# Gate vectors of a two-block transformer kernel as rows through DRAM instead of through TensorE

## The edit

The diagonals, the twelve matmuls and the twelve copies are removed, with their PSUM bank turns. VectorE copies each gate column into a tile `gates`; ScalarE's queue stores it to a DRAM tensor, one 4-byte element at a time in feature order, and later, after the store's semaphore, reads it back broadcast to all 128 partitions (512 KB into SBUF). Stores 0, 1, 3 and 4 are issued in the gate and up phase of the feed-forwards (before the group named), with loads some groups or stages later; store 2 is before the last retention projection; store 5 and its load are issued back to back after the last weight split of `down2`. The last wait of TensorE on copied rows goes away, `decay`'s load waits for another count, and nine instead of eight matmuls of ones open the program.

```diff
-WARM = 8
+WARM = 9
@@ plan_psum: the jobs rows0 to rows5 (two banks each) leave the table
@@ buffers
-        dg = sb("dg", 88, [P, KT, P], F32R)
-        dgb = sb("dgb", 185.25, [P, KT, P], F32R)
...
+        gates = sb("gates", 176.75, [P, 6, KT])
+        gate_rows = nc.dram_tensor("gate_rows", (6, D), F32, kind="Internal").ap()
@@ gpsimd
-            pool.wait_ge(tp_done, JOB["rows1"] + 2)
+            pool.wait_ge(tp_done, JOB["h1"] + GROUPS)
             pool.dma_start(dt[:], decay).then_inc(decay_in, 16)
@@ tensor: every call of gate_rows goes, and
-                pe.wait_ge(sem("row_copied"), 12)
-            def gate_rows(name, n_done, dg=dg):
-                pe.wait_ge(dg_done, n_done)
-                for half in range(2):
-                    k = JOB[name] + half
-                    claim(k)
-                    pe.matmul(tp[k % BANKS][:], ones_r[:], dg[:, 4 * half:4 * half + 4, :].rearrange("p a b -> p (a b)"),
-                              start=True, stop=True).then_inc(tp_done, 1)
@@ scalar
+            def store_gate(n):
+                act.wait_ge(gate_cols, n + 1)
+                act.dma_start(gate_rows[n].rearrange("(k p) -> p k", p=P), gates[:, n, :],
+                              allow_slow_non_contiguous=True).then_inc(gate_out, 16)
+            def load_gate(n, row):
+                act.wait_ge(gate_out, 16 * (n + 1))
+                act.dma_start(row[:], gate_rows[n:n + 1, :].to_broadcast([P, D])).then_inc(gate_in, 16)
...
-            ffn("ffn0", "h0")
+            ffn("ffn0", "h0", {8: lambda: store_gate(0)})
-                    gate_rows("rows0", grow[0])
+                    load_gate(0, grow[0])
-            ffn("ffn1", "h1")
+            ffn("ffn1", "h1", {7: lambda: store_gate(1), 9: lambda: load_gate(1, grow[1])})
-            gate_rows("rows2", grow[0])
+            store_gate(2)
...
+                if gr == 1:
+                    load_gate(2, grow[0])
...
-            ffn("ffn2", "h2")
+            ffn("ffn2", "h2", {6: lambda: store_gate(3), 8: lambda: load_gate(3, grow[1]), 10: lambda: store_gate(4)})
...
+                if w == W0["down2"] + 2:
+                    load_gate(4, grow[0])
-            gate_rows("rows4", gfin)
-            gate_rows("rows5", grow[0])
+            store_gate(5)
+            load_gate(5, gfin)
@@ vector
-            def gate_diagonals(gate, read=None, dg=dg):
...
+            def gate_columns(n, gate):
+                v.tensor_copy(gates[:, n, :], gate).then_inc(gate_cols, 1)
...
-            ffn("ffn0", "h0")
+            ffn("ffn0", "h0", {7: gate_from_mod(0, 0, 24, 12, mod[:, 16:24])})
...
-            gated_post(0, use, w + GROUPS - 1, 9, grow[1][:], 8)
-            dve.wait_ge(sem("row_copied"), 12)
+            gated_post(0, use, w + GROUPS - 1, 9, grow[1][:], 6)
```

More of the change, by code:

```diff
@@ L130, in plan_psum @@
              ("norm2", 2, "norm"), ("dft1", 4, "split"),
-             ("rows0", 2, "row_copied"), ("norm2b", 2, "norm"), ("dft1b", 4, "split"),
-             ("norm3", 4, "norm"), ("h1", GROUPS, "split"), ("rows1", 2, "row_copied"),
-             ("norm4", 4, "norm"), ("sc", 4, "sc_read"), ("rows2", 2, "row_copied"),
+             ("norm2b", 2, "norm"), ("dft1b", 4, "split"),
+             ("norm3", 4, "norm"), ("h1", GROUPS, "split"),
+             ("norm4", 4, "norm"), ("sc", 4, "sc_read"),
              ("av", 8, "av_read"), ("ty", 8, "split"), ("norm5", 4, "norm"),
-             ("h2", GROUPS, "split"), ("rows3", 2, "row_copied"), ("rows4", 2, "row_copied"), ("rows5", 2, "row_copied")]
+             ("h2", GROUPS, "split")]
     for name, n, kind in table:
@@ L247, in program @@
         pt = [sb("pt_hi", 195.25, [P, 2, S], F32R), sb("pt_lo", 197.25, [P, 2, S], F32R)]
-        dg = sb("dg", 88, [P, KT, P], F32R)
-        dgb = sb("dgb", 185.25, [P, KT, P], F32R)
-        eyes = sb("eyes", 176.75, [P, P // 2])
-        modr = sb("modr", 174.3125, [P, 2, KT], F32R)
+        gates = sb("gates", 176.75, [P, 6, KT])
+        gate_rows = nc.dram_tensor("gate_rows", (6, D), F32, kind="Internal").ap()
         prod = sb("prod", 92, [P, 2, TT, 256])
@@ L346, in program @@
         cs_done = sem("cs_done")
-        dg_done = sem("dg_done")
+        gate_cols = sem("gate_cols")
+        gate_out = sem("gate_out")
+        gate_in = sem("gate_in")
         rot_done = sem("rot_done")
@@ L959, in _ @@
             tokens("dft1", 0, (0, 1))
-            gate_rows("rows0", 1)
             turn_halves("norm2", xn, 1, 2, 4)()
@@ L968, in _ @@
             ffn("ffn1", "h1", turn_tile("norm3", xn, 1, xn_done, 6), "norm3")
-            down("down1", "h1", after={(4, 1): lambda: gate_rows("rows1", 2),
-                                       (GROUPS - 3, 1): turn_tile("norm4", xn, 0, xn_done, 7)})
+            down("down1", "h1", after={(GROUPS - 3, 1): turn_tile("norm4", xn, 0, xn_done, 7)})
             turned_head(W0["rva"], USE["rva"], turn_tile("norm4", xn, 1, xn_done, 8), "norm4")
@@ L988, in _ @@
                         mm.then_inc(tp_done, 1)
-            gate_rows("rows2", 3, dgb)
             def turn_head(hd):
@@ L1019, in _ @@
             ffn("ffn2", "h2", turn_tile("norm5", xn, 1, xn_done, 10), "norm5")
-            down("down2", "h2", after={(2, 1): lambda: gate_rows("rows3", 4), (GROUPS - 3, 0): lambda: gate_rows("rows4", 5, dgb),
-                                       (GROUPS - 2, 0): lambda: gate_rows("rows5", 6)}, last=True)
+            down("down2", "h2", after={}, last=True)
         @block.scalar
@@ L1148, in hidden_his, with ffn @@
                 hi(k, gt[0][:, 2 * j:2 * j + 2, :], _two(tp[k % BANKS][:], k))
-            def ffn(name, jobs):
+            def ffn(name, jobs, rows):
                 w, use = W0[name], USE[name]
                 for j in range(GROUPS):
+                    if j in rows:
+                        rows[j]()
                     pair_ready(w + 2 * j + 1)
@@ L1379, in _ @@
             boundary(W0["fo"] + 3, RQ["norm3"], "norm3", 7, moda[:, 1, :], mod[:, 24:32])
-            ffn("ffn1", "h1")
+            ffn("ffn1", "h1", {7: lambda: store_gate(1), 9: lambda: load_gate(1, grow[1])})
             for w in range(W0["down1"], W0["down1"] + GROUPS - 4):
-                if w == W0["down1"] + 4:
-                    gate_rows("rows1", grow[1])
                 tick(w)
@@ L1431, in _ @@
             boundary(W0["ro"] + 7, RQ["norm5"], "norm5", 11, moda[:, 3, :], mod[:, 72:80])
-            ffn("ffn2", "h2")
-            for w in range(W0["down2"], W0["down2"] + GROUPS - 1):
-                if w == W0["down2"] + 3:
-                    gate_rows("rows3", grow[1])
+            ffn("ffn2", "h2", {6: lambda: store_gate(3), 8: lambda: load_gate(3, grow[1]), 10: lambda: store_gate(4)})
+            for w in range(W0["down2"], W0["down2"] + GROUPS - 4):
                 tick(w)
@@ L1567, in gated_post @@
                 ready(use, t, w, halves)
-                dve.wait_ge(sem("row_copied"), rows)
+                dve.wait_ge(gate_in, 16 * rows)
                 p = (use + t) % 2
@@ L1583, in mod_scale @@
                                             op0=ALU.add, op1=ALU.mult))
-            diagonals = [0]
-            def gate_diagonals(gate, read=None, dg=dg):
[L1588 to L1600, removed]
+            def gate_columns(n, gate):
+                v.tensor_copy(gates[:, n, :], gate).then_inc(gate_cols, 1)
             def hidden_los(jobs, j):
@@ L1605, in hidden_los, with ffn @@
                 lo(k, gt[1][:, 2 * j:2 * j + 2, :], gt32[:, 2 * j:2 * j + 2, :], tp[k % BANKS][:].rearrange("p (a b) -> p a b", a=2))
-            def ffn(name, jobs):
+            def ffn(name, jobs, columns):
                 w, use = W0[name], USE[name]
                 for j in range(GROUPS):
+                    if j in columns:
+                        columns[j]()
                     dve.wait_ge(silu_done, GROUPS * int(name[-1]) + j + 1)
@@ L1806, in gate_u @@
                     v.tensor_tensor(u[:, t, :], u[:, t, :], vg[:, t, :], ALU.mult).then_inc(b_out, 1)
-            v.tensor_tensor(eyes[:], idn[:, 0:P // 2], idn[:, P // 2:P], ALU.add)
             dve.wait_ge(hg_in, 32)
@@ L1903, in _, with gate_from_mod, go @@
             norm_jobs("norm1", 1, colv("ffn_pre", 0, 8))
-            ffn("ffn0", "h0")
+            def gate_from_mod(n, a, b, used, gate):
+                def go():
+                    mod_columns(a, b, used)
+                    gate_columns(n, gate)
+                return go
+            ffn("ffn0", "h0", {7: gate_from_mod(0, 0, 24, 12, mod[:, 16:24])})
             w = W0["down0"]
@@ L1910, in _ @@
                     hidden_los("h0", GROUPS - 1)
-                    mod_columns(0, 24, 12)
                     mod_scale(0, 8, colv("mix_g", 0, 8))
-                    gate_diagonals(mod[:, 16:24])
             post(RQ["ffn"], 0, USE["down0"], prow[:, 1, :])
@@ L1982, in boundary @@
                 norm_jobs(name, 1, scale, shift)
```

(21 more changed lines are left out.)

## What the kernel has to compute

```python
def swiglu(h, w_in, w_out):
    gate, up = jnp.split(h @ w_in, 2, axis=-1)
    return (jax.nn.silu(gate) * up) @ w_out

def second_block(x, c, ...):
    c_act = jax.nn.silu(c)
    for i in range(DEPTH_2):                      # 2 layers
        mod = c_act @ w_ada[i] + b_ada[i]         # 6 vectors of 1024
        sh1, sc1, g1, sh2, sc2, g2 = jnp.split(mod, 6, axis=-1)
        h = modulate(rmsnorm(x, norm_mix_g[i]), sh1, sc1)
        m = fourier_mixer(h, w_o) if i == 0 else retention_mixer(h, ...)
        x = x + g1[:, None, :] * m
        h = modulate(rmsnorm(x, norm_ffn_g[i]), sh2, sc2)
        x = x + g2[:, None, :] * swiglu(h, w_ffn_in[i], w_ffn_out[i])
    shf, scf = jnp.split(c_act @ w_ada_final + b_ada_final, 2, axis=-1)
    return modulate(rmsnorm(x, final_norm_g), shf, scf)
```

## Baseline

| | before |
|---|---|
| time, median of three runs | 1133.56 us (1133.5 to 1134.17) |
| span of the profiled execution | 1130.7 us (its own time was not kept) |
| TensorE matmul busy | 1121.9 us, 99% of the span, 5824 matmuls |
| TensorE weight load busy | 958.3 us, 85% |
| VectorE busy | 848.1 us, 75% |
| ScalarE busy | 544.5 us, 48% |
| mean granted TensorE clock | 0.999 of full speed |
| DMA of the weight stream's queue | 60.3% of 16 engines' span, 251.67 MB |

### Its profile

How to read it: one execution, slowest core, us unless ns; L and a number is a source line. 1 busy time by engine, 2 the same in 40 slices (tenths; PEclk the granted TensorE clock), 3 DMA queues, 4 the chain that set the end, 5 groups by cost and what they waited for, 6 DMA issues and landing times.

```text
span 1130.7 us, 14049 instructions
## 1 busy us (share of the span) xinstructions
PE 1121.9 (99%) x5824; PEld 958.3 (85%) x5824; DVE 848.1 (75%) x971; ACT 544.5 (48%) x552; POOL 31.3 (3%) x51
## 2 busy tenths in 40 slices
PE   9999999999999999999999999999999999999997
PEld 7998998888888888888888888889988888888886
DVE  7899879977676767566677677479977866767675
ACT  6756456624644344355645353453433435434432
POOL 1000000000100000000000000000001000000000
PEclk9999999999999999999999999999999999999999
DMA  8864553457566778544477768557763664877760
GB/s 292 307 244 149 200 184 138 153 190 299 186 250 272 283 275 307 206 147 149 149 254 269 300 259 325 194 210 289 294 221 112 242 242 162 306 291 262 308 234 38
DMA packets 37967, 259.82 MB, mean 230 GB/s; under 512 B 4240, under 2 KB 4752, under 8 KB 7440
## 3 DMA queue, kind: packets, MB, share of 16 engines
q1 hardware_dynamic: 36000, 251.67, 60.3%
q0 software_dynamic: 1616, 7.08, 1.7%
q10 hardware_dynamic: 288, 0.17, 0.1%
HBM read 257.86 MB, written 1.05 MB: 229 GB/s over the span
## 4 chain that ended last, share of the span: by engine, by line
PE 97%; DVE 1%; issue 1%; DMA 1%; ACT 0%; SPq 0%; POOLq 0%; POOL 0%; DVEq 0%
PE pair L488 28%; PE pair L481 20%; PE pair L571 12%; PE pair L553 12%; PE pair L518 5%; PE pair L514 5%; PE pair L591 4%; PE tp L639 3%; PE tp L727 3%; PE tp L1010 1%; PE tp L754 1%; PE tp L986 1%; DMA raw<-stream 1%; PE pair L854 1%; PE pair L948 1%
## 5 line engine op out<-in xcount | busy, mean ns | idle before, releaser
L1470 DVE TENSOR_TENSOR w_lo<-raw,w_hi 128x2048 fp32r<-128x2048 f32 x180 | 409.4, 2288 | 79.3 <-ACT w_hi L1038 78.9
L1038 ACT ACTIVATE w_hi<-raw 128x2048 fp32r<-128x2048 f32 x180 | 344.5, 1917 | 229.1 <-DMA raw<-stream 133.2
L488 PE MATMUL pair<-w_hi,ht_lo 128*128 128x512 f32 x456 | 177.9, 390 | 0.0
L488 PE MATMUL pair<-w_lo,ht_hi 128*128 128x512 f32 x456 | 177.6, 389 | 0.0
L488 PE MATMUL pair<-w_hi,ht_hi 128*128 128x512 f32 x456 | 177.4, 389 | 0.0
L1479 DVE SCALAR_TENSOR_TENSOR raw<-raw,crow 128x1024 f32<-128x1024 f32 x112 | 132.3, 1219 | 0.3 <-DMA raw<-stream 0.3
L488 PEld LDWEIGHTS pair<-w_hi,ht_lo 128*128 128x128 f32 x456 | 85.6, 188 | 18.0 <-DVE ht_lo L1530 0.5
L488 PEld LDWEIGHTS pair<-w_lo,ht_hi 128*128 128x128 f32 x456 | 85.6, 188 | 17.9
L488 PEld LDWEIGHTS pair<-w_hi,ht_hi 128*128 128x128 f32 x456 | 85.6, 188 | 17.5
L481 PE MATMUL pair<-w_hi,ht_lo 128*128 128x512 f32 x328 | 92.6, 404 | 0.0
L1156 ACT ACTIVATE prod<-pair 128x512 f32<-128x512 f32 x33 | 19.7, 598 | 149.6 <-PE pair L488 149.6
(11 more groups left out here) (318 smaller groups left out, 1807.0 us busy)
## 6 DMA issues: line engine op xcount, KB each, us to landing
raw<-stream SPq DMA_DIRECT2D x236, 1024.0 KB, 4.9
raw<-stream SPq DMA_DIRECT2D x8, 256.0 KB, 6.3
xres<-x SPq DMA_DIRECT2D x2, 512.0 KB, 5.0
prow<-rows POOLq DMA_DIRECT2D x1, 1024.0 KB, 9.2
xres<-x POOLq DMA_DIRECT2D x2, 512.0 KB, 5.1
dt<-decay POOLq DMA_DIRECT2D x1, 1024.0 KB, 9.1
csr<-dft POOLq DMA_DIRECT2D x1, 768.0 KB, 6.0
sgw<-sg_wT POOLq DMA_DIRECT2D x1, 512.0 KB, 5.6
```

The source lines that it names most:

```text
L488: mm = pe.matmul(pair[use % 2][:, t, :], a[:, 4 * c + k, t * P:(t + 1) * P], b[:, w % WS, k * 512:(k + 1) * 512], start=(c == 0 and k == 0 ...
L1038: sc.activation(w_hi[:, w % WS, :], raw[:, n % RAW, :], ACT.Copy).then_inc(hi_done, 1)
L1470: v.tensor_tensor(w_lo[:, w % WS, :], raw[:, n % RAW, :], whi32[:, w % WS, :], ALU.subtract).then_inc(raw_done, 1)
```

## On the chip

Run time went up by 1.0%.

The changed kernel takes 1144.85 us (median of four runs, 1143.39 to 1146.2) against 1133.53 us for the kernel before: the ratio is 1.0102, with a 95% interval of 1.009 to 1.0113. It is 11.3 us slower; the prediction was 2.4 us faster.

What follows compares the result with a forecast made beforehand. TensorE, busy for 99% of the span, was taken to bound the kernel. Five pairs at 0.46 us (2.3 us) plus 0.2 us for a restart made 2.5 us off 1133.56: 1131.1 us, range 1130.3 to 1132.8.

Steps and rivals of the forecast that it cites:

- the removed matmuls leave the time: TensorE's queue: each removed pair saves 0.46 us, five pairs in unbroken streams 2.3 us; with the restart 2.5 us.
- The pair ahead of the second tile's turn: Sixth pair, at 511.25: TensorE is about to wait for VectorE's half tile there, so its removal gives nothing.
- The pair ahead of the last retention projection: One of the five pairs counted at 0.46 us, with 0.2 us added for the restart around it.
- the stores' and loads' delays stay in the slack of about three chunks: Weight stream: weights are split about three chunks ahead of TensorE, so added stores and loads were expected to cost nothing.
- some 9 us are left at the end, of which store and load need 6 to 8: Kernel end: some 9 us for last store then load, estimated at 6 to 8 us from a 2.6 us transfer.
- The strongest way to the other side: Kernel end: slow scattered store, last row 4 us late, VectorE's closing chain late, about 1134.5 us; slower had chance 0.08.
- The extra warming matmul: Program start: the added matmul falls into idle time before the input lands, so it costs nothing.

## Looking back

### Why the prediction was wrong

The main cause of the measured outcome: the six stores to DRAM, written as 1,024 dense single elements of 4 bytes, took 10.1 to 14.5 us to land, 13.6 in the median. The first five held the weight stream meanwhile, and the last came late for the closing chain. With the same bytes stored as runs of 32 bytes, and nothing else changed, the kernel took 1130.62 us instead of 1144.85. With the same 1,024 single elements 512 bytes apart in DRAM it took 1130.60.

- **That the removed matmuls leave the time** was right. It was forecast that the six pairs of matmuls save 2.5 us, to 1131.1 us. With the stores as runs of 32 bytes the kernel took 1130.62, 2.5 us under the 1133.1 of the kernel before in the same series. Four of the six pairs gave it: the one in the middle down projection 0.5 us and the three at the end 1.5 us, close to the 0.46 each that was forecast. This is read from where VectorE's `gated_post` starts in the four places (0.07, 0.58, 0.59 and 2.13 us earlier than before). The pair ahead of the second tile's turn was given nothing, and gave nothing: the wait for VectorE behind it grew from 0.2 to 0.6 us. The pair ahead of the last retention projection was given 0.66 us and gave nothing either, as the wait for `ar_lo` behind it grew from 0.2 to 0.7 us. So the traces account for some 2.1 us, and that the medians meet the forecast to 0.1 us is in part luck: the runs of the kernel before lie between 1132.34 and 1134.91.
- **That the stores' and loads' delays stay in the slack of about three chunks** is the step that failed first. The forecast gave the stores no time of their own here. The loads, of 512 KB each, were indeed harmless: they landed in 3.5 to 5.8 us, and the fast kernel with run-wise stores has all six. But behind a dense store the stream moved 56 GB/s for 5 us where it had run at 378, ScalarE got its next chunk after a wait of 8.49 us, and TensorE ran out of weights. Against the kernel with run-wise stores TensorE lost 0.7 us by the first store, 0.4 by the second, nothing by the third, 1.0 by the fourth and 6.8 by the fifth. The fifth stands just ahead of the last down projection. TensorE stood still there twice for 2.3 us, and some 1.7 us more went into a stretch at half the granted clock. With the five earlier stores alone element-wise, the time was 1142.33 us; TensorE lost nothing by the fourth store there and 7.5 us by the fifth, so the loss at the fifth does not hang on one at the fourth. Why the fifth costs more than the others is not shown.
- **That some 9 us are left at the end, of which store and load need 6 to 8** is the step that failed second, by the same term. The room was there, with run-wise stores even 10.8 us, because the store goes out when the last weight split starts and not when it ends; store and load together took 5.1 us of it. The price of the element-wise store was wrong. The estimate took the 2.6 us of a contiguous 512 KB transfer as its measure, and the store took 11.15 us with the stream at its end, and the load 4.1 us. With only the last store element-wise, VectorE's closing chain started 5.6 us late and the time was 1135.79 us. The strongest way to the other side had been named right (a slow scattered store, 4 us late, 1134.5 us), though 4 us on top of 1131.1 make 1135.1, and slower had a chance of only 0.08. It was named for the tail alone; that the same store also stops the stream was not in it.
- **The extra warming matmul** was taken to cost nothing. No run took it away alone, so this is not shown; the kernels with nine of them and quick stores were the fastest.

The Trainium skill, page "DMA: Bandwidth & Descriptors", section "Rules for kernel authors", says that a strided last dimension turns into one descriptor per element and should be rearranged. The packets agree with the first half: those under 512 bytes rose from 4,240 to 10,576. But that count stayed the same with the elements 512 bytes apart, where the time was 1130.60 us; here it was not the count that cost.

The same page of the Trainium skill, section "Anatomy of one DMA — SWDGE (gpsimd) path", says of DMAs issued from GpSimd that their fixed cost is mostly the receipt of the last write, which can be a surprisingly long delay when the target is HBM. The last store, issued from ScalarE, looks the same: its packets were all recorded by 1113.4 us, the DMA share was 0.00 from 1115 to 1120 us, and its semaphore was there only for the load's issue at 1122.88. But the target alone does not make the delay, as the same 4 KB in runs of 32 bytes went to the same place in 1.4 us.

### What to carry to other kernels

A store's cost was here neither its bytes nor its number of elements, but how its small writes lie in DRAM: lay the vector out so that each partition writes one run (32 bytes were enough), or keep single elements apart (512 bytes in ten runs, 64 bytes in one). Ask of every DMA that is added beside a stream how long it holds the shared engines, and ask it again where a transfer must land before the end: the same store cost in both places. When a store and its read-back are chained, price the landing of the store from a row of its own kind, and not from a contiguous transfer.

### What was not expected of the hardware

- A store of 4 KB in 1,024 dense writes of 4 bytes landed in 13.6 us; as 128 writes of 32 bytes in 1.4 us; as 1,024 writes 64 bytes apart in 3.3 us and 512 bytes apart in 4.9 us (medians of six stores).
- A store on ScalarE's queue held the stream, which has a queue of its own on SyncE: the stream fell to 56 GB/s behind it.
- The last store's 1,040 packets were all recorded in the first 1.7 us; its landing came 9.4 us later, with next to nothing on the DMA engines between.
- TensorE's granted clock fell after one of its two long waits, and not after the other. The engine had stood still for 2.30 us until 1069.31. From 1071 to 1073 us the granted clock was 0.50, the lower of its two levels (1.2 and 2.4 GHz), and from 1070 to 1075 it was 0.66 on average; 19 matmuls started in these 5 us where 24 do otherwise. After the second wait, of 2.29 us until 1082.12, it stayed at 1.00. With only the first five stores element-wise, TensorE stood still for 5.66 us until 1080.25, and the clock was 0.50 from 1077 to 1083. This is part of what the held stream cost, and no run took it away alone.
